# Prompt attention: scores of three head pairs as three fp32r products of high and low parts, split by GpSimd

### What is the reference?

```python
    def block(args):
        qb, start = args                       # 128 queries
        s = jnp.einsum('bqhd,bkhd->bhqk', qb, k) * scale
        q_pos = start + jnp.arange(Q_BLOCK, dtype=jnp.int32)
        s = jnp.where(key_pos[None, :] <= q_pos[:, None], s, -jnp.inf)
        p = jax.nn.softmax(s, axis=-1)
        ctx = jnp.einsum('bhqk,bkc->bqhc', p, ckv_f)
        return jnp.einsum('bqhc,chv->bqhv', ctx, w_uv_f)
```

### Which lines change?

For head pairs 1 to 3 GpSimd writes fp32r copies (high parts) of keys and queries and the remainders (low parts), and the scores are the sum in PSUM of three fp32r products, high by high, high query by low key, low query by high key. Head pair 0 keeps its float32 matmul. The keys of a pair are split head by head into two buffers, the queries block by block into three buffers. The buffers lie over tiles that are no longer used at that time.

```diff
--- before.py
+++ after.py
@@ -842,6 +842,9 @@
                     window(i // 2)
 
 
+QS = 3
+
+
 def attend_prompt(nc, io, keep):
 
 
@@ -856,6 +859,10 @@
         nmax = c.sb("nmax", [P, 2])
         total = c.sb("total", [P, 2])
         inv = c.sb("inv", [P, 2])
+        k_hi, k_lo = (c.at(n, [DH, 2, 2, SEQ], F32R, keep.used_up + 16 * SEQ * i) for i, n in enumerate(("k_hi", "k_lo")))
+        q_hi, q_lo = (c.at(n, [DH, QS, 2, P], F32R, keep.used_up + 32 * SEQ + 8 * QS * P * i)
+                      for i, n in enumerate(("q_hi", "q_lo")))
+        assert keep.used_up + 32 * SEQ + 16 * QS * P <= keep.used_up_end
         S = c.ps("S", [P, 2, SEQ])
         T = c.ps("T", [P, 2, 512])
         O = c.ps("O", [P, 2, 512])
@@ -865,6 +872,8 @@
         turned, kept = c.sem("turned"), c.sem("kept")
         mixed, out_kept = c.sem("mixed"), c.sem("out_kept")
         stored = c.sem("stored")
+        k_hi_done, k_lo_done, q_hi_done, q_lo_done = (c.sem(n) for n in ("k_hi_done", "k_lo_done", "q_hi_done",
+                                                                        "q_lo_done"))
 
 
         items = [(hp, i if hp % 2 == 0 else PT - 1 - i, e) for hp in range(NH // 2) for i in range(PT)
@@ -890,10 +899,18 @@
                 if n >= 2:
                     pe.wait_ge(exped, n - 1)
                 h = 2 * hp + e
+                if hp >= 1:
+                    pe.wait_ge(k_lo_done, 2 * (hp - 1) + e + 1)
+                    pe.wait_ge(q_lo_done, n // 2 - PT + 1)
                 for a in range(0, (i + 1) * P, 512):
                     z = min((i + 1) * P, a + 512)
-                    last = nc.tensor.matmul(S[:, n % 2, a:z], keep.qT[:, h, i * P:(i + 1) * P], keep.kT[:, h, a:z],
-                                            start=True, stop=True)
+                    if hp == 0:
+                        last = nc.tensor.matmul(S[:, n % 2, a:z], keep.qT[:, h, i * P:(i + 1) * P], keep.kT[:, h, a:z],
+                                                start=True, stop=True)
+                        continue
+                    for j, (q, k) in enumerate(((q_hi, k_hi), (q_hi, k_lo), (q_lo, k_hi))):
+                        last = nc.tensor.matmul(S[:, n % 2, a:z], q[:, (n // 2) % QS, e, :], k[:, hp % 2, e, a:z],
+                                                start=(j == 0), stop=(j == 2))
                 last.then_inc(scored, 1)
 
             def turn(n):
@@ -929,6 +946,37 @@
                     mix(n // 2 - 1)
                 turn(n)
             mix(len(items) // 2 - 1)
+
+        @block.gpsimd
+        def _(pool):
+            def split_keys(hp, e):
+
+                if hp >= 3:
+                    pool.wait_ge(scored, 2 * PT * (hp - 2) + 2 * PT)
+                h, n = 2 * hp + e, 2 * (hp - 1) + e
+                nc.gpsimd.tensor_copy(k_hi[:, hp % 2, e, :], keep.kT[:, h, :]).then_inc(k_hi_done, 1)
+                pool.wait_ge(k_hi_done, n + 1)
+                nc.gpsimd.tensor_tensor(k_lo[:, hp % 2, e, :], keep.kT[:, h, :], k_hi[:, hp % 2, e, :].bitcast(F32),
+                                        ALU.subtract).then_inc(k_lo_done, 1)
+
+            def split_queries(s):
+
+                hp, i, _ = items[2 * s]
+                if s - QS >= PT:
+                    pool.wait_ge(scored, 2 * (s - QS) + 2)
+                src = keep.qT[:, 2 * hp:2 * hp + 2, i * P:(i + 1) * P]
+                nc.gpsimd.tensor_copy(q_hi[:, s % QS], src).then_inc(q_hi_done, 1)
+                pool.wait_ge(q_hi_done, s - PT + 1)
+                nc.gpsimd.tensor_tensor(q_lo[:, s % QS], src, q_hi[:, s % QS].bitcast(F32), ALU.subtract)\
+                  .then_inc(q_lo_done, 1)
+
+            split_keys(1, 0)
+            split_keys(1, 1)
+            for s in range(PT, len(items) // 2):
+                split_queries(s)
+                hp, j = divmod(s, PT)
+                if j in (2, 4) and 2 * (hp + 1) < NH:
+                    split_keys(hp + 1, j // 2 - 1)
 
         @block.vector
         def _(dve):
@@ -2267,10 +2315,12 @@
                 keep.qT = keep.room[0:DH, :].rearrange("p (h t) -> p h t", h=NH)
                 with ExitStack() as mid:
                     c = Ctx(nc, mid, "mid")
+                    keep.used_up = nc.sbuf_base
                     keep.uT = c.sb("uT", [P, len(WINDOWS), HIST + SEQ])
                     keep.usT = c.sb("usT", [P, len(WINDOWS), NB, HIST + 1])
                     keep.cqT = c.sb("cqT", [P, RQ // P, NT * P])
                     keep.ckvT = c.sb("ckvT", [P, RK // P, NT * P])
+                    keep.used_up_end = nc.sbuf_base
                     project_in(nc, io, keep)
                     keep.kT = c.sb("kT", [DH, NH, SEQ])
                     keep.v = c.sb("v", [P, PT, NH * DV])
```

### What does the profiler show before the change?

The page is one execution under the profiler, slowest core; times in us unless marked ns, Lnnn a source line. Parts: engine busy times, 40 slices in busy tenths (PEclk is TensorE's granted clock), DMA queues, the critical chain, the costliest instruction groups (busy, mean ns, idle before and its releaser), DMA issues. The chain is left out here.

```text
span 2310.5 us, 39954 instructions
## 1 busy us (share of the span) xinstructions
PE 2237.8 (97%) x15923; PEld 2010.7 (87%) x15923; DVE 1394.5 (60%) x2662; ACT 946.9 (41%) x1788; POOL 325.7 (14%) x412
## 2 busy tenths in 40 slices
PE   8989899899999999999999999989999999999998
PEld 7965466799999999999999987769999999978876
DVE  4316677566666666566666675546767676754444
ACT  4424566455454545454545563221211111133333
POOL 2106300501212212130303112100000000000000
PEclk9989999899999999999999999999999999999999
DMA  4110000710212212030304014221111111144553
GB/s 158 47 42 0 39 19 11 287 61 1 109 57 79 87 57 109 29 137 6 161 1 174 10 56 147 79 72 46 45 45 45 45 45 45 37 139 129 181 174 110
DMA packets 93449, 180.39 MB, mean 78 GB/s; under 512 B 9048, under 2 KB 64168, under 8 KB 84927
## 3 DMA queue, kind: packets, MB, share of 16 engines
q1 hardware_dynamic: 77789, 93.65, 12.8%
q0 software_dynamic: 15504, 84.60, 9.5%
HBM read 164.21 MB, written 14.33 MB: 77 GB/s over the span
## 5 line engine op out<-in xcount | busy, mean ns | idle before, releaser
L1769 DVE TENSOR_REDUCE ca_cells<-ca_sq 128x8 f32<-128x512 f32 x512 | 351.0, 686 | 257.3 <-ACT ca_sq L1591 254.7
L1591 ACT ACTIVATE ca_sq<-ca_KK 128x512 f32<-128x512 f32 x512 | 306.6, 599 | 382.5 <-PE ca_KK L1315 381.5
L1315 PE MATMUL ca_KK<-ca_w_hi,ca_hi 128*128 128x260 f32 x2048 | 432.2, 292 | 1.9 <-DVE ca_cells L1771 1.5
L1315 PE MATMUL ca_KK<-ca_w_lo,ca_hi 128*128 128x260 f32 x2048 | 412.4, 283 | 0.0
L1315 PE MATMUL ca_KK<-ca_w_hi,ca_lo 128*128 128x260 f32 x2048 | 412.3, 283 | 0.0
L1315 PEld LDWEIGHTS ca_KK<-ca_w_hi,ca_hi 128*128 128x128 f32 x2048 | 313.6, 189 | 4.6 <-issue 2.8
L1315 PEld LDWEIGHTS ca_KK<-ca_w_lo,ca_hi 128*128 128x128 f32 x2048 | 316.1, 189 | 0.0
L1315 PEld LDWEIGHTS ca_KK<-ca_w_hi,ca_lo 128*128 128x128 f32 x2048 | 315.2, 188 | 0.0
L1940 PE MATMUL gu_GU<-mlp_h_hi,gu_w_hi 128*128 128x344 f32 x1056 | 225.2, 322 | 3.2 <-DVE gu_w_lo L1985 3.2
L1667 DVE TENSOR_TENSOR ca_lo<-ca_TT,ca_hi 128x512 fp32r<-128x512 f32 x256 | 175.8, 687 | 82.6 <-ACT ca_hi L1498 75.6
L1940 PE MATMUL gu_GU<-mlp_h_lo,gu_w_hi 128*128 128x344 f32 x1056 | 224.9, 321 | 0.0
(11 more groups left out here) (308 smaller groups left out, 3298.1 us busy)
## 6 DMA issues: line engine op xcount, KB each, us to landing
dn_raw<-in_w_down SPq DMA_DIRECT2D x44, 512.0 KB, 3.6
keep_w_uv<-in_w_gate SPq DMA_DIRECT2D x22, 512.0 KB, 3.8
gu_up_raw<-in_w_up SPq DMA_DIRECT2D x22, 512.0 KB, 3.9
keep_ctx<-in_w_down SPq DMA_DIRECT2D x22, 512.0 KB, 3.6
late_room<-in_x_prompt SPq DMA_DIRECT2D x8, 512.0 KB, 3.7
ca_m<-mixed_scratch SPq DMA_DIRECT2D x8, 512.0 KB, 4.2
ca_w_raw<-in_w_o SPq DMA_DIRECT2D x16, 256.0 KB, 2.6
ca_x<-in_x_prompt SPq DMA_DIRECT2D x8, 512.0 KB, 3.5
```

Source lines behind the costliest of these rows:

```text
L1315: last = nc.tensor.matmul(KK[:, t, half, 0:HALF], x[:, n % 2, t, ck, :], w[:, ck, half, par * (NH // 2):par * (NH // 2) + HALF], start=(m ...
L1591: nc.scalar.activation(sq[:, t], KK[:, t, :, KEYS[par]], ACT.Square).then_inc(squared, 1)
L1769: nc.vector.tensor_reduce(ss[:, par, 2 * n + t, :], sq[:, t].rearrange("p a (h d) -> p (a h) d", d=DN), AX.X, ALU.add).then_inc(summed, 1)
```

### What were the times without the change?

| | |
|---|---|
| median of three runs | 2309.66 us (2309.38 to 2311.16) |
| profiled execution | 2312.29 us, span 2310.5 us |
| TensorE busy, whole span | 2237.8 us, 97% |
| VectorE, ScalarE, GpSimd busy | 1394.5, 946.9, 325.7 us |
| prompt attention, window 262 to 420 us: busy TensorE, VectorE, ScalarE, GpSimd | 146.34, 109.75, 96.11, 0.78 us of 158 |
| granted TensorE clock in 262-302, 302-337, 337-374, 374-420 us | 0.87, 1.00, 1.00, 0.95 |

### What was predicted before the run?

TensorE was taken to bound prompt attention in the long blocks. Savings of 8.4 us for six heads, less about 1.5 us for short-block waits and about 4 us for 128-column matmuls, left near 3 us: 2306.5 us, range 2301.5 to 2311.0.

### Did it help?

New time over old: 1.0023, so close to no change.

The change took 2316.05 us (median of 24 executions) beside 2310.54 us for the kernel before (24), a ratio of 1.0023 with a 95% interval of 1.0017 to 1.0030: 5.5 us slower. The prediction had 2306.5 us, with 2301.5 to 2311.0.

A forecast was written before the change was run, and what follows sets the result against it.

The forecast's parts named there:

- Three fp32r products of 512 columns save about 0.17 us over float32: Attention scores on TensorE: three fp32r products take 0.68 us per 512 columns where float32 takes 0.86.
- 8.4 us of TensorE's time, of which 1.5 us are lost to waits in short blocks and 4 us to matmuls of 128 columns; 3 us remain: Prompt attention scores, six heads: 1.4 us saved per head, 8.4 us in all, with near 3 us remaining after losses.
- the narrow one: Two 128-column matmuls per head (blocks 0 and 4): three products cost up to 0.47 us more each; about 4 us taken.
- the forecast's own line: Line through the fp32r savings at 512 and 344 columns, giving 0.12 us per 384 columns and 0.06 per 256.
- GpSimd is idle here and its passes leave three query buffers of lead, so few waits: Attention stage: splitting keys and queries of six heads takes GpSimd some 45 us in over 100, so few waits.
- GpSimd's passes slow VectorE's division and peak: Rival in the attention stage: with the full narrow loss, time ends near 2312 us; slower by over 0.2% had chance 0.08.
- the full loss on narrow matmuls: 128-column matmuls, if three products cost no less than at 512 columns: 0.47 x 12 = 5.6 us back.
- slower by over 0.2%: Outcome class for the whole kernel, given chance 0.08, beside 0.60 for within 0.2% and 0.32 for faster.
- Later stages keep their length and only shift: Stages after prompt attention: their length was to stay the same, with only their start moving.

### Why was the prediction wrong?

The main cause of the 5.5 us is that the long passes in which GpSimd splits the keys into high and low parts hold VectorE. While GpSimd subtracts 1,024 columns (2.36 us, behind a copy of 1.05 us that held it at times too), VectorE's division of the softmax weights, which reads and writes SBUF, doesn't get done; one of 128 columns took 1.72 us where 0.28 is normal, and ended 0.08 us behind the subtraction. The transposes on TensorE read its result and waited, 5.0 us in all where it was 0.4 before. With the splits run but every score left in float32, the stage took 7.25 us more than before in the profiled execution and the kernel 7.4 us more (ratio 1.0032, 1.0017 to 1.0047). With the products of the change but only the splits made while the first head pair is scored (the later ones left out), the stage took 7.35 us less than with the change. With the keys split in pieces of 256 columns, so that no GpSimd instruction takes over 0.75 us on average, the cost in the stage fell to 0.2 us under float32 scores (kernel ratio 1.0000, 0.9991 to 1.0009), and with the three products the kernel took 2308.39 us (ratio 0.9987, 0.9978 to 0.9995), faster than before. The Trainium skill, in SBUF — State Buffer, section "Who interferes with whom", says that VectorE in a two-port mode and GpSimd contend for one shared port pair: whichever issues first has it for its whole instruction, and the other fully blocks. Which mode the division ran in isn't shown here. On the blocking the traces agree: the division, issued second, was held until the pass ended, while a peak pass, which reads PSUM, took its usual 0.29 us inside the same subtraction (over 1,024 columns 1224 ns in both kernels).

In the profiled execution of the change the span grew by 6.9 us. The stage accounts for 2.2 us of it: 5.1 us gained by the products, with only the early splits run, and 7.35 us lost to the later splits. Another 3.3 us lie between the stage and the main products of the next one, and 1.1 us ahead of the stage, where the program is the same.

Point by point:

- **Three fp32r products of 512 columns save about 0.17 us over float32.** Nearly right. The six products of block 7 took 1.46 us where two float32 matmuls took 1.72, a gain of 0.13 us per 512 columns, with the first product's 0.31 us among them where the others come every 0.23 us; an undisturbed block of two heads at 1,024 columns went from 6.88 to 6.23 us, 0.16 us for each 512 columns.
- **8.4 us of TensorE's time, of which 1.5 us are lost to waits in short blocks and 4 us to matmuls of 128 columns; 3 us remain.** The sum was too low. Without the later splits, pairs 1 to 3 took 102.55 us instead of 108.16, so 5.6 us reached the end of the stage. The mis-sized term is the narrow one: it was priced at 0.47 us per matmul on the bound that a 128-column product costs no less than a 512-column one. Three of them started within 0.37 us (413.84, 413.98, 414.10, next work at 414.21), where the float32 matmul took 0.23 (410.56 to 410.79). That is 0.14 us more for each, and 1.7 us for twelve, where 4 us were taken. For 256 columns the forecast's own line gives a gain of 0.07 us and not 0.06, which is 0.1 us in the sum.
- **GpSimd is idle here and its passes leave three query buffers of lead, so few waits.** This is the step that failed. The 45 us of work were right (47.5 measured) and so was the lead: TensorE never waited for a split. The step looked only for waits on the split's result, not for what the passes take from VectorE, which cost 7.35 us of the stage. The prediction did name "GpSimd's passes slow VectorE's division and peak" as a way to the other side, but the peak was not slowed, the price needed the full loss on narrow matmuls to reach 2312 us, and the clock was not in it; slower by over 0.2%, which is what came, had a chance of 8 in 100.
- **Later stages keep their length and only shift.** Wrong by 3.3 us in the profiled execution, in two parts. First, the last store of the attention stage, 512 KB as before, landed after 4.2 us instead of 2.6, and the next stage waits for it. In the four kernels with the three products a 16 KB packet of instructions starts 0.6 us behind the store's issue and ends 1.98 to 2.22 us behind it, and the store landed after 4.15 to 4.40 us, each time 2.17 or 2.18 us behind the packet's end; in the three kernels with float32 scores no such packet lies within the store, and it landed after 2.6 us. So the store most likely waits behind that packet; no run moved the packet alone. Second, the start of the next stage took 16.0 us instead of 14.3, at a clock of 0.50 instead of 0.62. It also took 16.0 us at 0.50 with whole splits and float32 scores, and 14.1 to 14.7 us in both kernels with key pieces and in the one without the later splits, so the products don't explain it; why the clock stayed down isn't shown. The later landing, of 1.8 us there, is one reason why the 6.6 us that the stage gained with key pieces came out as 3 us of the kernel.

The clock adds to the cost. In the profiled execution of the change it fell to 0.50 at 346.8 us, 1.6 us behind a wait of TensorE of 1.07 us for a held division, and stood there until 357 us, where it had stood at 1.00 before; two of the blocks in that stretch took 10.39 us where they took 6.41 without the later splits. TensorE's waits for the division were 3.4 us longer than without the later splits (5.0 and 1.6 us), of the 7.35 us that the stage lost. How much of the rest is the clock wasn't separated, and with the last key splits moved to longer blocks the clock also fell in the short blocks, in one execution, without a key split near them. With whole splits and float32 scores, executions ended at 2312 to 2314 us with a mean granted clock of 0.984 to 0.986, or at 2322 us with 0.981 to 0.983, which points to a large share of the clock. The Trainium skill, in TensorE: Matmul & The Clock Gate, Part 1, says that the clock gate goes by how busy TensorE has been and names two states, 1.2 and 2.4 GHz. The stretches at 0.50 and at 1.00 agree with the two levels.

### What carries over to other kernels?

Work moved to an idle GpSimd isn't free when VectorE has SBUF-to-SBUF scaling or copies on the path: cost it by the length of the longest single GpSimd instruction against the slack of those passes, and not by GpSimd's total or by its lead over the reader. Cutting a subtraction of 2.36 us into pieces of 0.75 us took the cost to the kernel from 7.4 us to none that can be measured here, though GpSimd's total grew. Where TensorE waits in short blocks, look at the granted clock too: here the stage lost 7.35 us where TensorE's added waits for the division were 3.4 us. And when a change adds instructions, look whether a packet of instructions has moved into a store that the next stage waits for.

### What did the runs show of the hardware?

- An fp32r product of 128 columns starts the next after 0.11 to 0.14 us: 414.10 behind 413.98, 413.98 behind 413.84. Products of 256 columns come every 0.11 to 0.12 us in the same trace (315.08, 315.19, 315.31), so from 256 down to 128 columns nothing more is gained, and there is no step up either.
- GpSimd's copy of 1,024 columns took 1054 ns and its subtraction 2356 ns; with each key in four pieces of 256 columns, the pieces took 427 and 745 ns on average, so a key cost GpSimd 4.7 us instead of 3.4.
- A 512 KB store landed after 2.6 us, or after 4.15 to 4.40 us where a 16 KB packet of instructions (1.4 to 1.6 us long) started 0.6 us behind the store's issue, ahead of its first own packet; the landing was 2.17 or 2.18 us behind the packet's end in each of four kernels, with one profiled execution each.
- While GpSimd subtracted in SBUF, VectorE's division from SBUF to SBUF did not end before the subtraction did (1.72 us instead of 0.28, 2.40 instead of 0.35), and a peak pass over 128 columns of PSUM took 0.29 us as ever.
